# Cache copies in 176 pieces of 1 MB, one beside each quarter of a projection group, and the compression's weights loaded one stage early

### Which function is being tuned?

```python
def even_layer(x, a_hists, conv_hist, ...):
    z = rms_norm(x, norm_g) @ w_in                     # 2048 -> 13312
    q, k, v, ga, glu, gb = split_cols(z, ...)
    full = jnp.concatenate([a_hists[g], jnp.stack([k[:, :, g], v[:, :, g]], axis=2)], axis=1)
    new_hists.append(full[:, full.shape[1] - keep:])   # the cache, moved on by the new rows
    mix = jnp.concatenate([o_a * silu(ga), o_b * silu(gb)], axis=-1)
    return x + mix @ w_out, new_hists, new_conv

def odd_layer(x, c_past, win_hist, ...):
    z = rms_norm(x, norm_g) @ w_in                     # q, six k/v parts, gate logits gl, gate gp
    o = nsa_attention(q, cs_full, win_full, ..., cmp_pos, cmp_w1, cmp_b1, cmp_w2)
    return x + (o * silu(gp)) @ w_out, rows, win_full[:, -keep:]

def compress(x, pos, w1, b1, w2):                      # 32 rows, 16 apart, to one compressed row
    h = silu(einsum('bnlgd,lde->bnge', blocks + pos, w1) + b1)
    return einsum('bnge,ed->bngd', h, w2)
```

### What was edited?

The caches are cut into 176 pieces of 960 or 1008 KB, each laid out as 16 runs. 100 go in stage 1, 60 in stage 4, 16 in stage 7 and none in stage 6. Each waits for the w_hi products of one quarter (`hi_used`), so that one stands beside every quarter of groups 1 to 25 in stage 1, of the four plus eleven groups of stage 4, and of the four groups of stage 7. In stage 4 the page table, the small tables and the 4 MB of cmp_w1 are loaded by POOL, into room shared with xT and the gate logits' weights, behind the pieces of groups 2 to 5; POOL also stores xt, which SP did at the end. The load mix<-z now stands behind group 4's pieces and cmp.load(2). In stage 5 ACT loads no weights, SP reads each page number just before that page's load, PE multiplies both position sets before its first turn, and POOL's window rows go one sequence per loop step.

```diff
-    for g, parts, some in ((2, 4, (0, 1, 2)), (0, 1, (0,)), (1, 1, (0,)), (2, 4, (3,))):
-        keep = (GROUPS[g][0] - NQ) // parts
-        m = 816 if g == 2 else keep * 2
+    for g, parts, n in ((2, 17, 1280), (1, 4, 1024), (0, 1, 1024)):
+        size = (GROUPS[g][0] - NQ) // parts * row
         for b in range(NB):
             src = k.cache_a[g][b].rearrange("t a h d -> (t a h d)")
             dst = k.out_a_s[g][b].rearrange("t a h d -> (t a h d)")
-            for i in some:
-                lo = i * keep * row
-                pieces.append((dst[lo:lo + keep * row].rearrange("(m n) -> m n", m=m),
-                               src[lo + NQ * row:lo + (NQ + keep) * row].rearrange("(m n) -> m n", m=m)))
+            for lo in range(0, parts * size, size):
+                pieces.append((dst[lo:lo + size].rearrange("(m n) -> m n", n=n),
+                               src[lo + NQ * row:lo + NQ * row + size].rearrange("(m n) -> m n", n=n)))
     return pieces
+PIECES = [100, 60, 16]
+
+
+def stage_pieces(k, stage):
+    lo = sum(PIECES[:stage])
+    assert len(k.cache_pieces) == sum(PIECES)
+    return k.cache_pieces[lo:lo + PIECES[stage]]
...
-                pieces = k.cache_pieces[0:15] + k.cache_pieces[32:40]
+                pieces = stage_pieces(k, 0)
                 sent = 0
 
                 def send(groups):
 
                     n = 0
                     for g in groups:
-                        pool.wait_ge(proj.tile_done, 4 * g + 4)
-                        pool.dma_start(*pieces[sent + n]).then_inc(copied, 16)
-                        n += 1
+                        for q in range(4):
+                            pool.wait_ge(proj.hi_used, 4 * g + q + 3)
+                            pool.dma_start(*pieces[sent + n]).then_inc(copied, 16)
+                            n += 1
                     return n
 
-                sent += send((1, 2, 3, 4))
+                sent += send((1, 2, 3))
                 pool.wait_ge(proj.z_stored, 16 * 5)
                 pool.dma_start(u, k.zt[Z_A:Z_A + WB, :].rearrange("(c p) t -> p c t", p=P)).then_inc(u_in, 16)
                 pool.dma_start(e, k.zt[Z_GT:Z_GT + WB, :].rearrange("(c p) t -> p c t", p=P)).then_inc(u_in, 16)
-                sent += send((6, 7))
+                sent += send((4, 5, 6, 7))
                 pool.wait_ge(c_evac, 4)
                 pool.dma_start(k.out_conv_p, crow[0:H, 0, :]).then_inc(c_stored, 16)
                 for b in range(NB):
                     pool.dma_start(k.out_conv_s[b, H - NQ:H, :], crow[b * NQ:(b + 1) * NQ, 1, :]).then_inc(c_stored, 16)
-                sent += send((8, 9, 10, 11, 12, 13, 14, 15, 16, 17))
+                sent += send(range(8, 20))
                 pool.wait_ge(o_ready, KB)
                 pool.dma_start(k.mt[NH * HD:, :].rearrange("(c p) t -> p c t", p=P), y[:, :, :]).then_inc(o_stored, 16)
                 pool.wait_ge(o_stored, 16)
 
                 for buf, z in ((u, Z_GA), (y[:, :, :], Z_GB)):
                     pool.dma_start(buf, k.zt[z:z + WB, :].rearrange("(c p) t -> p c t", p=P)).then_inc(gate_in, 16)
-                sent += send((19, 20, 21, 22, 23))
+                sent += send((20, 21, 22))
                 for i, buf in enumerate((u, y[:, :, :])):
+                    if i:
+                        sent += send((23, 24))
                     pool.wait_ge(gate_ready, KB * (i + 1))
                     pool.dma_start(k.gate[i * WB:(i + 1) * WB, :].rearrange("(c p) t -> p c t", p=P), buf).then_inc(gate_stored, 16)
-                sent += send((24, 25))
+                sent += send((25,))
...
+    def load_small(self, eng):
+        eng.dma_start(self.ptab[:, :], dram_ap(self.k.page_table, 0, [(NB * NPG, 1), (1, NB * NPG)])).then_inc(self.small, 16)
+        eng.dma_start(self.pos[:, :], self.k.cmp_pos).then_inc(self.small, 16)
+        eng.dma_start(self.b1[:, :], self.k.cmp_b1).then_inc(self.small, 16)
+        eng.dma_start(self.w2[:, :, :], self.k.cmp_w2.rearrange("a e d -> e a d")).then_inc(self.small, 16)
+
+    def load(self, eng, part):
+        i, l = part // 2, slice(part % 2 * CB // 2, (part % 2 + 1) * CB // 2)
+        eng.dma_start(self.w1[:, i, l, :], self.k.cmp_w1[i][l].rearrange("l d e -> d l e")).then_inc(self.loaded, 16)
...
-                sp.dma_start(view(k.xt), xT[:, :, :]).then_inc(xt_stored, 16)
...
-                pieces = k.cache_pieces[15:23] + k.cache_pieces[40:46]
+                pieces = stage_pieces(k, 1)
                 link = Chain(pool, x.chain)
 
-                def send(n):
-                    pool.dma_start(*pieces[n]).then_inc(copied, 16)
+                def send(of, g, q):
+                    pool.wait_ge(of.hi_used, 4 * g + q + 3)
+                    pool.dma_start(*pieces[4 * g + q + (0 if of is out else 16)]).then_inc(copied, 16)
 
                 for g in range(4):
+                    for q in range(4):
+                        send(out, g, q)
                     pool.wait_ge(out.z_ready, 4 + 4 * g + 4)
-                    if g < 3:
-                        send(g)
                     for t in range(4 * g, 4 * g + 4):
                         x.squares(pool, link, t)
-                for n in range(3, len(pieces)):
-                    pool.wait_ge(proj.tile_done, 4 * (n - 3) + 8)
-                    send(n)
-                    if n == 5:
+                pool.dma_start(k.xt.rearrange("(k p) t -> p k t", p=P), xT[:, :, :]).then_inc(xt_stored, 16)
+                cmp.load_small(pool)
+                for g in range(proj.n_groups):
+                    for q in range(4):
+                        send(proj, g, q)
+                    if g == 2:
+                        pool.wait_ge(xt_stored, 16)
+                        pool.wait_ge(x.summed, 1)
+                        pool.wait_ge(x.ready, KT)
+                        pool.wait_ge(gl_done, 1)
+                    if 2 <= g < 6:
+                        cmp.load(pool, g - 2)
+                    if g == 4:
 
                         pool.wait_ge(proj.z_stored, 16 * 5)
                         pool.dma_start(mix[:, :, :], k.z2[Z2_GP:, :].rearrange("(k p) t -> p k t", p=P)).then_inc(gate_in, 16)
@@ -1405,6 +1478,8 @@
                 pool.dma_start(k.gate.rearrange("(k p) t -> p k t", p=P), mix[:, :, :]).then_inc(gate_stored, 16)
                 pool.wait_ge(gate_stored, 16)
                 pool.wait_ge(copied, 16 * len(pieces))
+                pool.wait_ge(cmp.small, 64)
+                pool.wait_ge(cmp.loaded, 64)
...
-                for n, p in enumerate(k.cache_pieces[46:48]):
-                    pool.wait_ge(out.tile_done, 4 * n + 8)
+                for n, p in enumerate(stage_pieces(k, 2)):
+                    pool.wait_ge(out.hi_used, n + 3)
                     pool.dma_start(*p).then_inc(copied, 16)
-                pool.wait_ge(copied, 32)
+                pool.wait_ge(copied, 16 * PIECES[2])
...
-                sp.dma_start(ptab[:, :], dram_ap(k.page_table, 0, [(NB * NPG, 1), (1, NB * NPG)])).then_inc(pt_in, 16)
-                sp.wait_ge(pt_in, 16)
+                def page_of(b, pg):
+                    return sp.value_load(cmp.ptab[0:1, bass.ds(b * NPG + pg, 1)], min_val=0, max_val=k.cache_c_kv.shape[0] - 1)
 
                 def pages_of(b):
-                    return [sp.value_load(ptab[0:1, bass.ds(b * NPG + pg, 1)], min_val=0, max_val=k.cache_c_kv.shape[0] - 1)
-                            for pg in range(NPG)]
+                    return [page_of(b, pg) for pg in range(NPG)]
 
                 def load_raw(b, first=False):
-                    page = pages_of(b)
+                    page = None if first else pages_of(b)
                     for pg in range(NPG):
                         n = pg * NPIECE // NPG
                         if not first and pg % (NPG // NPIECE) == 0:
                             sp.wait_ge(raw_turned, b * NR + (NRK - NR + 2 * n + 2))
                             settle(sp, k)
 
-                        rows = k.cache_c_kv[bass.ds(page[pg], 1)].rearrange("a (n l) c g d -> (a l) n (c g d)", l=CS)[:, :, 0:2 * CKV]
+                        rows = k.cache_c_kv[bass.ds(page_of(b, pg) if first else page[pg], 1)].rearrange("a (n l) c g d -> (a l) n (c g d)", l=CS)[:, :, 0:2 * CKV]
...
+                def rows_of(b):
+                    pool.dma_start(k.out_win_s[bass.ds(b, 1), 0:WIN - NQ].rearrange("b t c g d -> (b t) (c g d)"),
+                                   k.cache_c_win[bass.ds(b, 1), NQ:WIN].rearrange("b t c g d -> (b t) (c g d)")).then_inc(rows_out, 16)
+                    pool.dma_start(k.out_win_s[bass.ds(b, 1), WIN - NQ:WIN].rearrange("b t c g d -> (b t) (c g d)"),
+                                   k.kv2[bass.ds(b * NQ + NP, NQ), 4 * CKV:]).then_inc(rows_out, 16)
+
+                with pool.Fori(1, NB) as b:
+                    fill_q(b)
+                    rows_of(b)
+                rows_of(0)
...
-                for b in range(NB):
```

(29 more changed lines are left out.)

94 lines of the change are left out of this document (41 added, 53 removed).

### What does the profiler show before the change?

One profiled execution on the slowest core, in us unless ns is written; L12 is line 12 of the kernel. 1 busy time (PEld: TensorE's weight loads), 2 busy tenths in 40 slices (PEclk: granted clock), 3 DMA queues, 4 the chain that ended last, 5 costly groups with the idle time before them and its releaser, 6 DMA issues. The chain is left out here.

```text
span 2878.1 us, 49626 instructions
## 1 busy us (share of the span) xinstructions
PE 2411.9 (84%) x18820; PEld 2140.5 (74%) x18820; DVE 1270.3 (44%) x2311; ACT 752.2 (26%) x1100; POOL 184.1 (6%) x326
## 2 busy tenths in 40 slices
PE   6799999899689559995679999962599999877597
PEld 3799999888589436664569999962488888666496
DVE  2436699635166123332344536720043334426545
ACT  1333333333043112220133322211133333213321
POOL 1000100000000310000023200002100000000000
PEclk8899999999899779995579999985799999958799
DMA  4787888865678799994388688888745454225382
GB/s 133 271 325 282 298 322 323 289 205 165 239 249 315 248 374 380 405 349 152 97 287 283 223 306 315 323 307 164 258 147 161 146 187 149 74 67 183 135 321 76
DMA packets 260279, 686.04 MB, mean 238 GB/s; under 512 B 31814, under 2 KB 83823, under 8 KB 256557
## 3 DMA queue, kind: packets, MB, share of 16 engines
q1 hardware_dynamic: 213790, 415.74, 41.9%
q0 software_dynamic: 17312, 229.03, 21.9%
q10 hardware_dynamic: 29072, 39.82, 4.2%
HBM read 631.32 MB, written 250.80 MB: 306 GB/s over the span
## 5 line engine op out<-in xcount | busy, mean ns | idle before, releaser
L414 DVE TENSOR_TENSOR w_lo<-w,w_hi 128x2048 fp32r<-128x2048 f32 x180 | 415.1, 2313 | 346.5 <-ACT w_hi L352 333.4
L352 ACT CAST w_hi<-w 128x2048 fp32r<-128x2048 f32 x176 | 335.4, 1908 | 791.8 <-DMA w<-in_w_in_even 220.9
L318 PE MATMUL zb<-xh,w_hi 128*128 128x320 f32 x1664 | 496.8, 312 | 33.0 <-ACT w_hi L348 20.6
L318 PE MATMUL zb<-xT_lo,w_hi 128*128 128x320 f32 x1664 | 494.4, 311 | 0.0
L318 PEld LDWEIGHTS zb<-xh,w_hi 128*128 128x128 f32 x1664 | 316.9, 190 | 34.5 <-ACT w_hi L348 20.7
L318 PEld LDWEIGHTS zb<-xT_lo,w_hi 128*128 128x128 f32 x1664 | 316.4, 190 | 0.2
L324 PE MATMUL zb<-xh,w_lo 128*128 128x320 f32 x1664 | 267.5, 313 | 15.5 <-DVE w_lo L414 15.5
L324 PEld LDWEIGHTS zb<-xh,w_lo 128*128 128x128 f32 x1664 | 254.0, 192 | 16.6 <-DVE w_lo L414 16.6
L1865 PE MATMUL hb<-xtc,cmp_w 128*128 128x254 f32 x1024 | 252.8, 384 | 0.0
L318 PE MATMUL zc<-xh,w_hi 128*128 128x320 f32 x704 | 208.9, 311 | 8.0 <-ACT w_hi L352 6.6
L318 PE MATMUL zc<-xl,w_hi 128*128 128x320 f32 x704 | 208.3, 310 | 0.0
(11 more groups left out here) (372 smaller groups left out, 3424.5 us busy)
## 6 DMA issues: line engine op xcount, KB each, us to landing
out<-in_cache_a_kv POOLq DMA_DIRECT2D x32, 4080.0 KB, 16.5
w<-in_w_in_even SPq DMA_DIRECT2D x104, 1024.0 KB, 7.5
ka<-in_cache_a_kv SPq DMA_DIRECT2D x24, 2048.0 KB, 13.1
va<-in_cache_a_kv SPq DMA_DIRECT2D x24, 2048.0 KB, 15.0
w<-in_w_in_odd SPq DMA_DIRECT2D x44, 1024.0 KB, 10.1
raw<-in_cache_c_kv SPq DMA_DIRECT2D x128, 256.0 KB, 4.0
sel<-in_cache_c_kv SPq DMA_DIRECT2D x128, 256.0 KB, 5.5
out<-in_cache_a_kv POOLq DMA_DIRECT2D x8, 4032.0 KB, 21.6
```

Source lines behind the costliest of these rows:

```text
L318: ins = pe.matmul(self.banks[c][:, 0:T], self.hi[:, q % 2, j, c * P:(c + 1) * P], x[:, q * self.kq + j, :], start=(q == 0 and j == 0 and m ...
L352: act.copy(self.hi[:, q % 2, :, :], self.wt[:, q % 4, :, :]).then_inc(self.hi_ready, 1)
L414: dve.tensor_tensor(self.lo[:, q, :, :], self.wt[:, q, :, :], self.hi[:, q % 2, :, :], ALU.subtract).then_inc(self.lo_ready, 1)
```

### What were the times without the change?

| | us |
|---|---|
| three runs | 2875.43, 2876.9, 2877.23 (median 2876.9) |
| the profiled execution | 2879.94 |
| its span | 2878.1 |
| PE busy | 2411.9 (84%) |
| DVE, ACT, POOL busy | 1270.3, 752.2, 184.1 |

### What happened to the run time?

New time over old: 0.970, so faster.

The median of the changed kernel is 2786.32 us in four runs (2778.3 to 2797.01), that of the kernel before 2876.16; the ratio is 0.970, its 95% interval 0.9655 to 0.9745. Run again with the experiments it gave 2788.89 us in six runs (2785.73 to 2797.66), ratio 0.9698 [0.9673, 0.9723]. Forecast were 2774 us and a range of 2748 to 2800.

The account below looks back on a forecast made before the run. It held that TensorE, busy 2411.9 of 2878.1 us, loses time where copies and loads are badly ordered, not to short bandwidth. The terms −43.5 + 1.5 − 10.6 + 21 − 11 − 52 − 8 sum to −102.6: median 2774 us, range 2748 to 2800.

Parts of the forecast that it names:

- The gate's load (+21): Odd projection of stage 4: mix<-z, issued later, lands at E + 19 (E: group's end) and PE stands; +21 us.
- Stage 4, the two long steps (−10.6): Odd projection: steps of 33.86 and 36.32 us against 28.16 shrink, but a late w_lo of 3.3 us stays; −10.6 us.
- Stage 1, the burst and the last group (−43.5): Stage 1: the standstill near 770 with the next step (30.5 us) and the last group's loss (13.0) go; −43.5 us.
- Stage 1, the end (+1.5): End of stage 1: the last piece, sent beside the last quarter, lands in 5.3 us behind the last stores; +1.5 us.
- Stage 4, the end (−11): Last z store to stage 5: 5.5 MB drain instead of 11.1, so 14.7 us for 25.7; −11 us.
- Stage 5 (−52): Start of stage 5: PE's first turn of the second sequence's raw pages at 66.4 us instead of 118.7; −52 us.
- Stage 6 (−8): Stage 6: nine copies go, and with them DVE's waits for Toeplitz tiles; −8 us (−6.7 to −11).
- Smaller pieces (0): Groups with pieces: the rows make the copy queue's work 5.0 us a group longer, hidden, adding nothing to the sum.
- The slower one: Rival: the copy queue's longer work, 5.0 us in each of 44 groups, isn't hidden; 2994 us, chance 0.03.
- The load that is hidden: Rival, stage 4: piece and weights ahead of the mix load move faster, so it is hidden; 2755 us, chance 0.15.
- Dragging weights: Rival, stage 4: compression weights hold the mix up 10 us more and delay quarters in four groups; 2796 us, chance 0.15.
- Surviving bursts: Rival, stage 1: two groups' pieces still go at once behind the wait for y; −22 us, 2796 us, chance 0.09.

Follow-up runs that it names:

- the kernels with two drains: The changed kernel with mix<-z behind group 4's first piece and POOL drains ahead of the last group's pieces in stages 1 and 4: 2760.37 us, ratio 0.9605.

### Why was the prediction right, term by term?

The time lies 12 us above the forecast and in its range. Of the large terms, the gate's load came as forecast (19.7 for 21), stage 1's burst and last group and stage 4's end within 2 us; stage 5 gained 5.6 us less, and the end of stage 1 cost 7.0 where 1.5 was put. By stages the profile is 10.7 us over the forecast in stage 1, 2.2 in stage 4, 5.6 in stage 5 and 2.3 in stage 7; stages 2, 3 and 6 were 8.2 under it, which no term had foreseen, so part of the nearness is luck.

**The gate's load (+21).** Right in place, mechanism and size. Group 4's last products ended at 1701.5 (E) and the load landed at 1720.2 (issued at 1701.09, 19.1 us), E + 18.7 (taken: E + 19); PE stood 17.6 us (18) and the step grew to 48.7, for 29.0 with the load issued early: 19.7, of which 2.1 are not the stop. The granted clock was 0.81 from 1701 to 1722 and 0.84 from 1722 to 1751, and 1.00 in the next group. A load of weights taken from ahead of it made PE's stop 5.7 us shorter.

**Stage 4, the two long steps (−10.6).** With the gate's load out of the way (the kernel with the early load) they are 33.0 and 29.0 us, for 33.9 and 36.3: −8.2. The late w_lo of 3.3 us stayed, as said.

**Stage 1, the burst and the last group (−43.5).** Near: the step of 66.7 for 94.7, the next 30.9 for 32.8, the last 30.1 for 43.3 are −43.1. The rest of stage 1's difference, some 5 us, lies in earlier steps; in the next profile of the same kernel the stage was 4.6 us shorter, so it is not told from the spread. The step is still 66.7 us and not 30.3, as the prediction's sign "steps of 30.3 us through stage 1" would have it, because it holds the convolution's products too: PE is busy for 64.8 of the 67 us from 708 to 775 (before, 64.7 of the 95 from 703 to 798).

**Stage 1, the end (+1.5).** This is a term that failed by a cost left out. The step "the last piece … lands in 5.3 us, at the stage's end" counted the landing and not POOL's drain behind it. It is at the landing of the last piece that the drain can start, and with 133 DMAs it lasts 10.35 us. From the last z store to the next stage it took 14.1 us for 7.1 before (964.90 to 971.97), +7. The kernel with a drain in the middle got 6.6 us of it back.

**Stage 4, the end (−11).** The last z store at 1895.66 and stage 5 at 1911.6 are 15.9 us (14.7 said), for 25.7: −9.8. 4.46 of the 15.9 are the drain again, but ACT's last stores land only 2 to 3 us before it ends, so no more than that can be gained by moving it; the kernels with two drains have 14.1 us here. That the 5.6 MB less to drain are what made the end shorter was not tested by itself.

**Stage 5 (−52).** The turn came at 74.7 us, not 66.4: −44, and the stage was 46.4 shorter. Of the 8.3 us missing, 0.9 are the start, 2.3 the issuing of the page loads (20.8 for 18.5), and 3.9 the stretch from there to sel (26.4 for 22.5), where q's loads took 13.2 us for 9.05 before. More to the point, its account of the cause was wrong in part. It read the whole delay as SP's, beside the compression's weights, and gave the window burst 0. Undone one by one, the weights cost 13 to 15 us and the burst 24 to 25. The table, gone from SP's start (first page load 0.9 us into the stage for 10.9), the page numbers read one by one and the moved position products were not undone by themselves. Before, and the earlier trace rows showed it: issued from 2029.45, the pages were turned only at 2063.75. These 34 us of landing were counted out by the sum, which set a landing of 4 us in their place, without asking what would make it so. The change took the burst away too, so the number came near all the same, and in that part by luck.

**Stage 6 (−8).** −12.4 in the first profile, −5.6 to −12.4 over the profiles with the same code. No wait for a Toeplitz tile is left among the waits, as the mechanism has it; no run put the copies back, so the rest of the gain isn't shown to be theirs.

**Stage 7 (0).** +2.3, and 1.4 to 4.4 over the profiles with the same code. All lie above the single profile of before (163.9), so the 8 MB more may cost something there; that was not tested.

**Smaller pieces (0).** Right: with one piece per quarter, and with halves, ordinary groups take 28.2 and 30.3 us as before. In the changed kernel a piece lands in 6.3 us in the median and a group has 28. The Trainium skill ("DMA: Bandwidth & Descriptors", section "Anatomy of one DMA — SWDGE (gpsimd) path") has about 2.0 us for each DMA of this queue besides its bytes; that the smaller pieces make the steps longer by it, no run here shows.

**Rivals.** The slower one fell with the halves: 233 DMAs at the same steps. The load that is hidden fell with the stop of 17.6 us. Dragging weights: in the odd projection PE waited for w_hi only in the one step. Surviving bursts would have left a stop near 770; there is none. Stage 5's turn gained 8 us less than forecast, the stage 2 to 10 over the profiles, not 22.

### What carries over to other kernels?

When copies pile up behind a wait, look first at how many of them can stand ahead of the next urgent load in the same order, and then at how large one is: here three groups' worth at once cost 30 us, one group's 4 MB at once some 5 to 11 in all the steps of stage 1 against one piece per quarter, and cutting pieces of 1 MB into halves nothing that can be told. A load that is needed soon must be issued before a filler of its own queue, not behind it; one line moved gave 19.7 us of a stage. And look what each stage's last instruction waits for after its data has landed: a drain of POOL that follows many DMAs can be paid once earlier, beside PE's work, and gives back at most the time from the other queues' last landing to its own end (it gave 6.6 us in stage 1, 1.8 in stage 4).

### What did the runs show of the hardware that had not been expected?

POOL's DRAIN at a stage's end lasted 0.29 us after 3 DMAs, 4.64 after 56 and 10.35 after 133, the last of them within 0.01 us in six profiles, with nothing in flight any more; a drain in the middle took its share over, and there, with DMAs still in flight, it ended 5.2 us after the last landing for 129 DMAs and 2.7 us for 67. The count alone does not set it: 181 DMAs with 96 halves gave 7.99 and 233 with 200 halves 4.31. And stages with the same code differ by 3 to 8 us from one profile to the next (stage 2: 342.0 to 348.6), stage 3 by 15 (119.3 to 134.4), which is why small terms were told from records of waits and not from sums.
